# Both squares of a tile computed on ScalarE, with GpSimd left to add them up

### Which function is being tuned?

```python
# end of first_block
x = x + sq_relu_mlp(rms_norm(x, norm_ffn_g[1]), ffn_w_up[1], ffn_w_down[1])   # h: square(relu(h @ up)) @ down
x = rms_norm(x, final_norm_g)
# start of second_block
h = rmsnorm(x, norm_mix_g_2[0])
proj = h @ gla_w_in_2[0]
...
def rms_norm(x, g):
    y = x * lax.rsqrt(jnp.mean(x * x, axis=-1, keepdims=True) + EPS)
    return y * g
```

### What was edited?

ScalarE squares each of the two tiles that a pass of D1 yields twice, once plain and once with the gain as its scale, into the four slots of `tmp2`, after its two roundings. Before them it waits until GpSimd has added what the pass before left there. GpSimd adds the two results to `ssq_x1` and `ssq`, the former first. The count of `pool_sq` in later norms is lowered by the eight products that are gone.

```diff
             zero("final1")
             nc.gpsimd.memset(ssq_x1[:], 0.0).then_inc(x1_sum, 1)
-            pool.wait_ge(gains_ready, 2)
-            before, sums = NORMS["final1"][2] - 4, sums_before("final1")
+            sums = sums_before("final1")
             with pool.Fori(0, 4) as i:
                 for j in range(2):
-                    pool.wait_ge(resid_ready, RT["D1"] + j + 1 + 2 * i)
-                    t = ds(2 * i + j, 1)
+                    pool.wait_ge(x1_squared, 4 * i + 2 * j + 2)
+                    pool.wait_ge(x1_sum, 1 + j + 2 * i)
+                    nc.gpsimd.tensor_tensor(ssq_x1[:], ssq_x1[:], tmp2[:, 2 * j + 1, :], ALU.add).then_inc(x1_sum, 1)
                     pool.wait_ge(pool_sum, sums + 1 + j + 2 * i)
-                    nc.gpsimd.tensor_tensor(sqt[:], x[:, t, :], x[:, t, :], ALU.mult).then_inc(pool_sq, 1)
-                    pool.wait_ge(pool_sq, before + j + 1 + 2 * i)
-                    pool.wait_ge(x1_sum, 1 + j + 2 * i)
-                    gain_sq = vec[:, ds(2 * i + VEC["final1_sq"] + j, 1)]
-                    nc.gpsimd.tensor_tensor(sqt_x1[:], sqt[:], gain_sq.broadcast_to([P, T]), ALU.mult).then_inc(x1_scaled, 1)
-                    pool.wait_ge(x1_scaled, 1 + j + 2 * i)
-                    nc.gpsimd.tensor_tensor(ssq_x1[:], ssq_x1[:], sqt_x1[:], ALU.add).then_inc(x1_sum, 1)
-                    nc.gpsimd.tensor_tensor(ssq[:], ssq[:], sqt[:], ALU.add).then_inc(pool_sum, 1)
+                    nc.gpsimd.tensor_tensor(ssq[:], ssq[:], tmp2[:, 2 * j, :], ALU.add).then_inc(pool_sum, 1)
...
-            def down(stage, names):
+            def down(stage, names, squares=None):
                 nc.scalar.preload_act_table(ACT.Sqrt)
                 with act.Fori(0, 4) as i:
                     for cc in range(4):
                         for j in range(2):
                             prep(C0[stage] + cc, j, (i, 4, 2))
+                    if squares is not None:
+                        act.wait_ge(pool_sum, sums_before(squares) + 1 + 2 * i)
                     for name, dst in names:
                         for j in range(2):
                             act.wait_ge(resid_ready, RT[stage] + j + 1 + 2 * i)
                             g = vec[:, ds(2 * i + VEC[name] + j, 1)]
                             round_tile(dst[:, ds(2 * i + j, 1), 0, :], x[:, ds(2 * i + j, 1), :], g)
+                    if squares is not None:
+                        for j in range(2):
+                            t = ds(2 * i + j, 1)
+                            nc.scalar.activation(tmp2[:, 2 * j, :], x[:, t, :], ACT.Square).then_inc(x1_squared, 1)
+                            g = vec[:, ds(2 * i + VEC[squares] + j, 1)]
+                            nc.scalar.activation(tmp2[:, 2 * j + 1, :], x[:, t, :], ACT.Square, scale=g).then_inc(x1_squared, 1)
...
-            down("D1", [("x1", act_a)])
+            down("D1", [("x1", act_a)], "final1")
```

More of the change, by code:

```diff
@@ L292, in build @@
         gains_ready = sem("gains_ready")
-        x1_scaled = sem("x1_scaled")
+        x1_squared = sem("x1_squared")
         x1_sum = sem("x1_sum")
@@ L597, in add @@
                 n, tiles, before, _, _ = NORMS[name]
-                t = before + m + step * i - (4 if n else 0)
+                t = before + m + step * i - (4 if n else 0) - (KD if n > NORMS["final1"][0] else 0)
                 pool.wait_ge(pool_sum, sums_before(name) + 1 + m + step * i)
```

### Where does the old version spend its time?

One profiled execution on the slowest core, in us unless ns is written; L12 is line 12 of the kernel. 1 busy time (PEld: TensorE's weight loads), 2 busy tenths in 40 slices (PEclk: granted clock), 3 DMA queues, 4 the chain that ended last, 5 costly groups with the idle time before them and its releaser, 6 DMA issues.

```text
span 1192.5 us, 26180 instructions
## 1 busy us (share of the span) xinstructions
PE 1168.7 (98%) x9666; PEld 1144.1 (96%) x9666; DVE 873.4 (73%) x1383; ACT 645.1 (54%) x1055; POOL 296.0 (25%) x285
## 2 busy tenths in 40 slices
PE   6999999999999999999999999999999999999997
PEld 6998999999997999999989999999999999999997
DVE  7776767656696776756667488988768778999853
ACT  4666555544446555644445556666554455666543
POOL 4001400012230600022400263444321025344421
PEclk9999999999999999999999999999999999999998
DMA  9642655555652566455454345554556555565451
GB/s 292 200 141 93 192 183 185 196 176 176 159 155 85 177 185 200 157 198 178 144 174 150 101 143 174 189 197 147 184 188 208 192 180 175 185 200 169 150 189 59
DMA packets 212098, 203.52 MB, mean 171 GB/s; under 512 B 11825, under 2 KB 211761, under 8 KB 212033
## 3 DMA queue, kind: packets, MB, share of 16 engines
q1 hardware_dynamic: 211888, 202.44, 53.3%
q10 hardware_dynamic: 144, 0.20, 0.1%
HBM read 201.57 MB, written 1.05 MB: 170 GB/s over the span
## 4 chain that ended last, share of the span: by engine, by line
PE 94%; DVE 3%; issue 1%; ACT 1%; POOL 1%; DMA 0%; DVEq 0%; POOLq 0%; ACTq 0%
PE gemm L724 28%; PE gemm L726 28%; PE gemm L725 28%; PE gemm L735 2%; PE gemm L736 1%; PE gemm L737 1%; DVE w_lo L1604 1%; PE score L915 1%; DVE act_a L1613 1%; PE score L1030 1%; PE misc L760 0%; DMA w_raw<-in_fox_w_in 0%; PE score L1033 0%; PE score L1133 0%; PE gemm L932 0%
## 5 line engine op out<-in xcount | busy, mean ns | idle before, releaser
L1604 DVE TENSOR_TENSOR w_lo<-w_raw,w_hi 128x1024 fp32r<-128x1024 f32 (+2 forms) x404 | 483.1, 1200 | 159.2 <-ACT w_hi L1243 157.5
L1243 ACT CAST w_hi<-w_raw 128x1024 fp32r<-128x1024 f32 (+2 forms) x404 | 401.5, 998 | 173.5 <-PE gemm L726 167.7
L724 PE MATMUL gemm<-act_a,w_hi 128*128 128x256 f32 x1704 | 484.9, 285 | 9.6 <-DVE act_a L1613 9.0
L726 PE MATMUL gemm<-act_a,w_lo 128*128 128x256 f32 x1704 | 480.6, 282 | 0.0
L725 PE MATMUL gemm<-act_a,w_hi 128*128 128x256 f32 x1704 | 479.2, 281 | 0.0
L724 PEld LDWEIGHTS gemm<-act_a,w_hi 128*128 128x128 f32 x1704 | 322.4, 189 | 14.5 <-DVE w_lo L1604 9.7
L725 PEld LDWEIGHTS gemm<-act_a,w_hi 128*128 128x128 f32 x1704 | 322.9, 190 | 0.1
L726 PEld LDWEIGHTS gemm<-act_a,w_lo 128*128 128x128 f32 x1704 | 322.5, 189 | 0.0
L724 PE MATMUL gemm<-hid,w_hi 128*128 128x256 f32 x864 | 243.3, 282 | 0.0
L726 PE MATMUL gemm<-hid,w_lo 128*128 128x256 f32 x864 | 242.9, 281 | 0.0
L725 PE MATMUL gemm<-hid,w_hi 128*128 128x256 f32 x864 | 242.3, 280 | 0.0
(11 more groups left out here) (268 smaller groups left out, 1398.8 us busy)
## 6 DMA issues: line engine op xcount, KB each, us to landing
w_raw<-in_ffn_w_up SPq DMA_DIRECT2D x76, 1024.0 KB, 5.2
w_raw<-in_ffn_w_down SPq DMA_DIRECT2D x32, 1024.0 KB, 5.0
w_raw<-in_gla_w_in SPq DMA_DIRECT2D x12, 1024.0 KB, 5.4
w_raw<-in_ffn_w_down SPq DMA_DIRECT2D x16, 768.0 KB, 4.2
w_raw<-in_sc_w_in SPq DMA_DIRECT2D x12, 1024.0 KB, 5.2
w_raw<-in_fox_w_in SPq DMA_DIRECT2D x11, 1024.0 KB, 5.8
w_raw<-in_ffn_w_down SPq DMA_DIRECT2D x16, 640.0 KB, 3.9
w_raw<-in_fox_w_out SPq DMA_DIRECT2D x4, 1024.0 KB, 4.9
```

Of the source, the lines that this page charges most:

```text
L724: nc.tensor.matmul(ps, wh[:, k, cols], act[:, k0 + k, 0, :], start=start and k == 0, stop=False)
L726: last = nc.tensor.matmul(ps, wl[:, k, cols], act[:, k0 + k, 0, :], start=False, stop=stop and k == nk - 1)
L1243: nc.scalar.copy(split_half(w_hi, nc_, nj), raw_half(nc_, nj)).then_inc(w_hi_ready, 1)
L1604: nc.vector.tensor_tensor(split_half(w_lo, nc_, nj), raw_half(nc_, nj), split_half(w_hi, nc_, nj).bitcast(F32), ALU.subtract).then_inc(w_l ...
```

### How long did it take before?

| | before |
|---|---|
| median of 3 runs | 1195.7 us |
| profiled execution: time, span | 1194.47 us, 1192.5 us |
| granted TensorE clock, mean | 0.995 |
| busy PE / DVE / ACT / POOL | 1168.7 / 873.4 / 645.1 / 296.0 us |
| chain that ended last, by engine | PE 94%, DVE 3%, ACT 1%, POOL 1% |
| D1, about 500 to 590 us: one half of a chunk on TensorE | 2.83 us |
| D1, GpSimd: L677, L681, L683, L684, eight of each | 8.5, 7.6, 9.6, 7.6 us |
| D1, ScalarE: a cast of `w_hi`, a rounding of x | 1.05, 0.51 us |
| TensorE (PE), 592 to 598 us | 3.96 us busy |

### What did the forecast say?

TensorE, 94% of the chain that ended last, was taken as the bound. Of its wait of about 1.9 us, about 0.3 would be left, so 1.6 us gained: 1194.1 us, range 1193.1 to 1195.6.

### What happened to the run time?

The edit hardly moved the run time (-0.34%).

The kernel after took 1190.9 us, the median of nine executions (1190.54 to 1192.51), against 1195.62 us for nine of the kernel before (1192.63 to 1197.64). The ratio is 0.9966, with a 95% interval of 0.9956 to 0.9976, so by it the change saves 4.1 us, and at least 2.9 (the two medians lie 4.7 us apart). That is more than the whole wait that it was aimed at.

The account below looks back on a forecast made before the run.

Parts of the forecast that it names:

- The wait's own part: TensorE's idle time before the column-sum matmuls, second down stage: about 1.9 us shrinks to about 0.3, gaining 1.6 us.
- the four squares on ScalarE: Last pass: they start at 591.69, take 0.42 us plain and about 0.5 with a gain, and end near 593.5.
- The term for GpSimd: Last pass: four additions from near 592.6, 0.8 to 1.6 us each, 3 to 5 us together, ending near 596.5, not 598.09.
- stopped once more: Second down stage: TensorE runs without a pause except one stop, 1.94 us, after the first half of GQK.
- The weight casts that slip behind the squares: ScalarE, down stage: casts start 1.8 us later, in earlier passes near 548 instead of 546.21, and no matmul waits.
- new table: ScalarE, at the squares: no table load expected, since a Square near the end runs between other functions without one.
- The forecast way to the slower side: Squares and slipped casts overdraw the slack: one us of TensorE idle in each of three passes, 1197.1 us; slower chance 0.05.
- the wait is all that there is to gain: TensorE's wait for GpSimd's last addition, about 1.9 us, is the whole possible gain; GpSimd's earlier work hides behind matmuls.

Follow-up runs that it names:

- lengthened: Kernel before with one more GpSimd addition, whose result nobody reads, between its last two additions of the last pass: 1195.89 us, ratio 1.0004 to before.

### Why was the prediction wrong?

It said that the time would fall by 1.6 us to 1194.1, and called the wait for GpSimd's sums, about 1.9 us, all that there was to gain. The kernel's median fell from 1195.62 to 1190.9 us; by the ratio, 0.9966 (0.9956 to 0.9976), it gained 4.1 us.

**The main cause.** TensorE's wait of 1.94 us for GpSimd's last sum cost its own length and, in a large share of the executions, half-speed time of TensorE behind it; the change cut the wait to 0.48 us, and most of both costs went. In the nine executions of each kernel the lowest time fell by 2.1 us, and the mean loss above the lowest time, the mark of half-speed stretches, from 2.6 to 0.6 us. The runs that show the wait to be the cause: with one more GpSimd addition, which puts 1.92 us of waiting back while the squares stay on ScalarE, the kernel took 1195.77 us, ratio 1.0008 to before, so the whole gain was lost. With the wait taken away from the kernel before, by leaving out GpSimd's product and addition for the last tile's part of the second sum, it took 1190.96 us, without any square on ScalarE.

**The wait's own part: near, and in part by luck.** The prediction had the four squares on ScalarE end near 593.5, GpSimd end near 596.5, and 0.3 us of the wait remain, for a gain of 1.6 us. Measured: 593.03, 596.30 and 0.48 us, and the sums started 1.8 us earlier. The lowest time of 9 executions after is 1190.54 us, against 1192.63 for the nine beside them and 1192.14 for 83: a difference of 2.1 or 1.6 us. The term for GpSimd, 3 to 5 us for four additions at 0.8 to 1.6 each, was not added up right: these bounds give 3.2 to 6.4 us, and the rows shown for the kernel before had only the slow kind, 1.59 and 1.70 us. The four took 3.8 us, because three of them began before VectorE's `w_lo` did and took 0.75 us each; at 1.6 us each GpSimd would have ended later than before. TensorE also stopped once more than the prediction said, 0.25 us at 592.5 for VectorE's low part of its input, and this stop shrank too. The weight casts that slip behind the squares started 1.35 us later, less than the 1.8 us forecast, and TensorE waited for none of them in the four passes of the down stage. ScalarE loaded no new table there. The forecast way to the slower side, TensorE idle in three of those passes, did not occur.

**The step that failed: "the wait is all that there is to gain".** With this step the prediction put the price of the clock at nothing: it held TensorE's rate to be the same in both kernels. In two of five traced executions of the kernel before, both of the usual length (1195.97 and 1195.64 us), the granted clock fell to 0.50, which is 1.2 GHz, at 599.1 and 599.6, right behind the idle time and the first of the sums, and was back at 2.4 GHz 3.4 us later. One such stretch costs 1.6 us: the matmuls of the gates (in the second network's mixer) began 9.2 us after the sums, against 7.7 us in an execution without it. A second stretch of 3.4 us, at 688 to 691 and of about the same price, and a clock that falls earlier among the last matmuls (0.5 us), make up the difference between 1195.97 and an execution of 1192.41 us that had none of them. The Trainium skill's page "TensorE: Matmul & The Clock Gate", section "What's actually happening", says that a gate sets the array's clock by how busy the array has been of late, and that the point at which it changes varies from one run of a kernel to the next. The traces agree: with 1.93 to 1.95 us of idle time, the clock fell to 0.50 behind it in two executions and not in three.

**That idle time, and not only delay, has a part.** Sixteen matmuls put into the wait of the kernel before, whose result nobody uses, moved nothing forward and still made it faster: 1194.0 us, ratio 0.9987 (0.9977 to 0.9996), with 2 of 12 executions over 3 us above the lowest, against 51 of 83 of the kernel before. Twelve such matmuls behind the short wait of the kernel after, 1.4 us of delay without idle time, gave 1193.44 us, where the idle delay gave 1195.77. None of the four traces with at most 0.48 us of idle time there fell near 600, and four of the seven with 1.92 to 2.48 us did.

**What stays open.** The stretch that begins near 687, in the second network, follows small matmuls with four rows (684.3 to 686.3 before, 682.5 to 684.5 after, in the traced executions). It came in 4 of 5 traced executions of the kernel before and in all four of the kernels with the wait restored, lengthened or filled, or with twelve more matmuls; it did not come in the traced one after, nor in the one with the wait taken away, the two that reach the small matmuls earliest. With the wait filled, the mean loss above the lowest time falls only from 2.8 to 1.9 us, where the kernel after has 0.6 us; so more than half of what the clock gave back is not explained by the idle time at 600. In two of the eleven traces the clock also fell near 16 us, where no edit acts, and this too is part of the spread. Whether the earlier moment at which the kernel after reaches that stage protects it, or nine executions were lucky, the runs don't settle: near 600 the traces and the two runs with extra matmuls point to the idle time, near 687 the cause is not shown.

**Why the page misled.** The profiled execution of the kernel before took 1194.47 us, 1.2 us under the median, and was one without the stretch at 600. The stretch at 687 could be read in it by windows of 2 us: clock 0.66 and 0.50, where the page's row of digits, fortieths of the span, showed a nine.

### What carries over to other kernels?

In a kernel like this one, where TensorE is busy 98% of the span, a wait of 2 us can cost twice its length, as the clock may fall behind it: add about 1.6 us for each half-speed stretch of 3.4 us, times the share of executions that have it. Look at the clock by stretches of 2 us and not in fortieths of the span, and set the lowest time and the median of many executions beside each other; here a gap of 3 us between them was the mark of something that comes in most executions but not in all. Before shortening a wait, see whether harmless matmuls in it already bring part of the gain.

### What the hardware did that was not expected

- A pause of 1.94 us in a stage with back-to-back matmuls was enough for the granted clock to go to 0.50 for 3.4 us in two of five traced executions of the same kernel, and not in the other three; and, with 1.92 us of pause in a kernel close to it, for nearly 7 us.
- The clock also fell with no idle time before it: at 686.7, behind 2 us of eight matmuls that use 4 rows (4*128), with TensorE shown busy throughout. Whether these matmuls are the cause is not shown: behind the same ones it held in three of eleven traces. The timeline of the kernel before has them:

```profile
684.32 1.99 PE L1172 MATMUL score<-g_ki,con 4*128 4x256 f32 x8
```

- A GpSimd addition of 128x256 took 0.74 us while VectorE was waiting, 0.75 us when `w_lo` began 0.13 us behind it, and 1.59 to 1.72 us when it began while VectorE's `w_lo` subtractions ran. This is also why GpSimd was done on time: the slipped casts kept VectorE waiting until 594.01.
- The relief went both ways. VectorE's two low parts of the last pass took 0.95 and 0.72 us beside GpSimd's additions, and 0.48 us each without them, so TensorE's stop for the last one shrank from 0.25 to 0.16 us and its next matmul began at 592.43 in place of 592.74. First before, then after:

```profile
590.86 0.95 DVE L1613 SCALAR_TENSOR_TENSOR act_a<-x,vec,act_a  x1
591.96 0.72 DVE L1613 SCALAR_TENSOR_TENSOR act_a<-x,vec,act_a  x1 [0.15 <-issue]
592.74 0.39 PE L724 MATMUL gemm<-act_a,w_hi 128*128 128x256 f32 x1 [0.25 <-DVE act_a L1613]
```
```profile
590.79 0.48 DVE L1614 SCALAR_TENSOR_TENSOR act_a<-x,vec,act_a  x1
591.90 0.48 DVE L1614 SCALAR_TENSOR_TENSOR act_a<-x,vec,act_a  x1 [0.62 <-ACT act_a L1254]
594.01 4.51 DVE L1605 TENSOR_TENSOR w_lo<-w_raw,w_hi 128x1024 fp32r<-128x1024 f32 x3 [1.63 <-ACT w_hi L1236]
```

- ScalarE's squares took 0.40 us plain and 0.49 us with a gain from memory, and started 0.3 us after one another where the plain one stood ahead.
